# Asking for the filters' weight slices one step earlier in a two-block transformer kernel

## The edit

`Hyena.w3(g, n)` waits until the low part of the slice before has been made, and issues the DMA of slice n. It was called at the head of each pass of GpSimd's loop, just ahead of the part that needs the slice. Now slice 1 is asked for in the stage before, right after slice 0 was read, and in pass n slice n + 2 is asked for right after slice n + 1 was read. Buffers, semaphores and the work itself stay the same.

```diff
@@ -1514,6 +1514,7 @@
             Hyena.rows(g, 0)
             S5Prep.keep(g, "e", 3)
             Hyena.w3_low(g, 0)
+            Hyena.w3(g, 1)
             g.wait_ge(pre_kept, 48 + 64)
             g.wait_ge(pre_kept_e, 64)
             g.dma_start(ar(B_TAB, 8 * 512), ins["hy_dft"][:, 0:8 * 512]).then_inc(dft_in, 16)
@@ -1702,10 +1703,11 @@
             for j in range(2, 6):
                 Paired.weight_low(g, 4 + j)
             for n in range(5):
-                Hyena.w3(g, n + 1)
                 if n % 2:
                     Hyena.rows(g, n // 2 + 1)
                 Hyena.w3_low(g, n + 1)
+                if n < 4:
+                    Hyena.w3(g, n + 2)
                 for j in (6, 7):
                     Paired.weight_low(g, 4 + 4 * n + j)
                 add_abs(n + 1)
```

## What the kernel has to compute

```python
def hyena_filters(L, w1, b1, w2, b2, w3, freq):
    ...
    hdn = jnp.sin(fr * (hdn @ w2.astype(f32) + b2.astype(f32)))
    h = (hdn @ w3.astype(f32)).reshape(L, HY_ORDER, 2, HY_WIDTH)
    ...
    h = h * decay[:, None, None, :]
    h = h / (jnp.sum(jnp.abs(h), axis=(0, 2), keepdims=True) + EPS)
    zero = jnp.zeros((1, HY_ORDER, HY_WIDTH), f32)
    return jnp.concatenate([h[:, :, 0], zero, h[:0:-1, :, 1]], axis=0)

def fft_long_conv(z, kfull):
    L = z.shape[1]
    zf = jnp.fft.rfft(z, n=2 * L, axis=1)
    kf = jnp.fft.rfft(kfull, n=2 * L, axis=0)
    return jnp.fft.irfft(zf * kf[None], n=2 * L, axis=1)[:, :L]

def hyena_mixer(u, conv_w, conv_b, w1, b1, w2, b2, w3, freq, skip):
    L = u.shape[1]
    uc = short_conv3(u, conv_w, conv_b)
    v, x1, x2 = jnp.split(uc, HY_ORDER + 1, axis=-1)
    k = hyena_filters(L, w1, b1, w2, b2, w3, freq)
    z = v.astype(jnp.float32)
    for o, gate_o in enumerate((x1, x2)):
        z = gate_o.astype(jnp.float32) * (fft_long_conv(z, k[:, o]) + skip[o].astype(jnp.float32) * z)
    return z.astype(u.dtype)
```

## The kernel as it stood

| | |
|---|---|
| measured, median of 3 | 4242.09 us |
| the profiled execution's own time | 4237.29 us |
| its span | 4235.5 us |
| PE, matmul | 4016.1 us busy, 95% of the span |
| PEld, weight load | 3109.3 us, 73% |
| DVE | 2028.2 us, 48% |
| POOL | 1508.9 us, 36% |
| ACT | 1324.8 us, 31% |
| in 830 to 1520 us (690 us, around the stage `Hyena`) | PE 630.13, DVE 473.32, ACT 182.96, POOL 128.53 us busy; granted clock 0.96 |

### Its profile

One profiled execution on the slowest core, in us unless ns is written; L12 is line 12 of the kernel. 1 busy time (PEld: TensorE's weight loads), 2 busy tenths in 40 slices (PEclk: granted clock), 3 DMA queues, 4 the chain that ended last, 5 costly groups with the idle time before them and its releaser, 6 DMA issues.

```text
span 4235.5 us, 49877 instructions
## 1 busy us (share of the span) xinstructions
PE 4016.1 (95%) x19447; PEld 3109.3 (73%) x19447; DVE 2028.2 (48%) x2301; ACT 1324.8 (31%) x2004; POOL 1508.9 (36%) x889
## 2 busy tenths in 40 slices
PE   7999999899989889799999999989999899999998
PEld 5777874568777764678788888876666588888886
DVE  4264755766777664841633143224454653323322
ACT  3224540323222112321422232234554633223222
POOL 1535750222112010122444444434444534444443
PEclk8999999999999999999999999999999899999999
DMA  6110024422122133831233333330000033333333
GB/s 236 41 35 20 1 93 157 149 97 88 70 73 76 70 128 108 195 110 59 90 98 95 100 95 98 100 114 21 26 26 21 16 129 94 94 99 99 95 99 104
DMA packets 119062, 372.95 MB, mean 88 GB/s; under 512 B 18036, under 2 KB 33695, under 8 KB 115120
## 3 DMA queue, kind: packets, MB, share of 16 engines
q1 hardware_dynamic: 97808, 292.19, 22.3%
q0 software_dynamic: 13008, 60.30, 4.0%
q10 hardware_dynamic: 8080, 18.15, 1.2%
HBM read 330.18 MB, written 38.06 MB: 87 GB/s over the span
## 4 chain that ended last, share of the span: by engine, by line
PE 65%; issue 15%; POOL 8%; DVE 7%; ACT 2%; DMA 2%; SPq 1%; POOLq 0%; ACTq 0%; DVEq 0%
PE banks L279 22%; PE banks L3293 6%; POOL w_parts L264 6%; PE banks L700 5%; PE banks L1379 4%; PE banks L1790 4%; PE banks L1274 3%; PE banks L294 3%; PE banks L1015 2%; PE banks L1002 2%; PE banks L3367 2%; PE banks L3396 2%; PE banks L3383 1%; PE banks L1821 1%; DMA w_ring<-in_weights 1%
## 5 line engine op out<-in xcount | busy, mean ns | idle before, releaser
L264 POOL TENSOR_TENSOR w_parts<-w_ring,w_parts 128x1024 fp32r<-128x1024 f32 x344 | 842.7, 2451 | 1091.3 <-ACT w_parts L257 1089.1
L279 PE MATMUL banks<-x_high,w_parts 128*128 128x512 f32 x2944 | 912.7, 390 | 0.0
L257 ACT ACTIVATE w_parts<-w_ring 128x1024 fp32r<-128x1024 f32 x344 | 364.6, 1060 | 1281.6 <-PE banks L279 1273.8
L279 PEld LDWEIGHTS banks<-x_high,w_parts 128*128 128x128 f32 x2944 | 552.9, 188 | 117.0 <-issue 2.3
L279 PE MATMUL banks<-x_low,w_parts 128*128 128x512 f32 x1472 | 573.0, 389 | 0.0
L279 PE MATMUL banks<-hidden_high,w_parts 128*128 128x512 f32 x1600 | 481.9, 391 | 6.0 <-POOL w_parts L264 6.0
L3501 DVE TENSOR_TENSOR_SCAN arena<-arena,flags 128x128 f32<-128x128 f32 (+3 forms) x192 | 248.5, 1306 | 251.2 <-ACT arena L3442 249.2
L279 PEld LDWEIGHTS banks<-hidden_high,w_parts 128*128 128x128 f32 x1600 | 301.7, 189 | 70.7 <-POOL w_parts L264 6.8
L3182 DVE TENSOR_TENSOR hidden_high<-banks,gate_temps 128x512 f32 (+1 forms) x88 | 60.9, 692 | 573.2 <-PE banks L279 573.0
L279 PEld LDWEIGHTS banks<-x_low,w_parts 128*128 128x128 f32 x1472 | 276.5, 188 | 59.1 <-issue 1.9
L1379 PE MATMUL banks<-parts_b,w_ring_low 128*128 128x512 f32 x896 | 301.0, 403 | 12.5 <-DVE resid_low L397 7.6
(11 more groups left out here) (487 smaller groups left out, 6775.9 us busy)
## 6 DMA issues: line engine op xcount, KB each, us to landing
w_ring<-in_weights SPq DMA_DIRECT2D x480, 512.0 KB, 3.6
arena<-in_hy_dft SPq DMA_DIRECT2D x11, 1536.0 KB, 6.1
s_cl<-arena POOLq DMA_DIRECT2D x4, 1152.0 KB, 5.4
resid<-in_xT ACTq DMA_DIRECT2D x2, 2048.0 KB, 25.8
arena<-in_ev_w_out ACTq DMA_DIRECT2D x8, 512.0 KB, 4.8
resid<-in_xT POOLq DMA_DIRECT2D x2, 2048.0 KB, 12.7
arena<-in_fn_seq POOLq DMA_DIRECT2D x2, 2048.0 KB, 17.2
resid_spill<-resid POOLq DMA_DIRECT2D x1, 4096.0 KB, 13.6
```

The lines of the kernel that those rows point to most:

```text
L257: nc.scalar.activation(WP[:, g % 2, 0, :], WR[:, (g % RING) * TILE:(g % RING + 1) * TILE], ACT.Identity).then_inc(w_hi, 1)
L264: nc.gpsimd.tensor_tensor(WP[:, g % 2, 1, :], WR[:, (g % RING) * TILE:(g % RING + 1) * TILE], WP[:, g % 2, 0, :].bitcast(F32), ALU.subtrac ...
L279: mm = nc.tensor.matmul(PS[:, bank + h // H, :], w[a][:, k % KB, :], srcs[b][:, k, at + h:at + h + H], start=(first and i + q == 0), stop= ...
```

## Forecast, written ahead of the run

The prediction took a short loop through TensorE, ScalarE and VectorE to set the pace, broken twice by a late slice. 4242 - 15.3 (two stalls) - 4 (faster matmuls) gave about 4223 us, range 4217 to 4229.

## Measured

The kernel now needs 0.62% less time.

The changed kernel takes 4214.95 us, the median of 4 runs (4212.77 to 4224.41), against 4243.25 us for the kernel before in the same comparison (4240.22 to 4245.75). The ratio is 0.9938, with a 95% interval of 0.9921 to 0.9955: between 19 and 34 us less (28 us by the medians). The profiled execution is the slowest of the first four, 4224.41 us, with a span of 4222.6 us; the one before had 4235.5 us.

What follows compares the result with a forecast made beforehand.

Steps and rivals of the forecast that it cites:

- ScalarE idles on the transfer of a slice: Second mixer's filter units: ScalarE waits 12.46 us for a late-requested slice; TensorE stands 8.68 and 8.74 us at two places.
- What ends last then is VectorE's mixed block: At both stalls TensorE restarts after VectorE's mixed block: 7.6 and 7.7 us less, 15.3 in all; about 1.1 us wait stays.
- The slices of the other steps were already in time: Other slice requests gain nothing; the first early one adds about half a microsecond of GpSimd issue ahead of a table.
- The way to the other side: Tables, weight tiles or the store arrive no earlier, or the clock falls elsewhere: about 4243 us; within 0.2% given 0.06.
- About 4 us come back as faster matmuls behind the stalls: The 32 matmuls after each stall, 8.94 and 9.58 us, return towards the usual 7.07: about 4 of 4.4 us.

## Looking back

### Why the gain was found and its size only in part

The main cause of the shorter time is that two requests for a filter slice no longer stand, in GpSimd's order, behind the store of the mixed blocks (finished blocks of the mixer's output, which VectorE must first multiply by the gate). The copy of the slice then no longer holds up ScalarE, and TensorE, which depends on ScalarE and VectorE, no longer stands. With these two requests alone moved, the kernel took 4227.28 us against 4242.59 us (ratio 0.9959, interval 0.9946 to 0.9972), and both stalls of TensorE fell from 8.7 to 0.9 us; with only the other three moved it took 4245.84 us (ratio 1.0006, 0.9997 to 1.0016), and both stalls stayed.

- **ScalarE idles on the transfer of a slice, and VectorE and TensorE starve behind it.** Right. ScalarE's wait, 25.0 us in two, is gone with the change. The transfer itself was never slow, about 2.9 us from issue to landing before and after; it was asked for too late.
- **What ends last then is VectorE's mixed block; 7.6 and 7.7 us less, and about 1.1 us of wait stays at each place.** Right to 0.2 us. TensorE waits 0.94 and 0.92 us, so 7.74 + 7.82 = 15.56 us went, where 15.3 were forecast. What told it was not the length of the wait (8.7 us) but the next thing that TensorE would have met.
- **The slices of the other steps were already in time, and the first early request costs about half a microsecond of issue.** Right as to the gain: with those three requests alone moved no gain was measured. The issue took 0.55 to 0.57 us, and no loss by it is seen in the traces.
- **The way to the other side was that the time saved is taken back at the next meeting point, by tables, weight tiles or the store.** None of these took it back: 20.84 us were won from the start of the 48 matmuls ahead of each stall to the end of the second inverse behind it. But a collision that was not foreseen appeared: with no stall to hide in, GpSimd's residues run beside a VectorE operation and stretch it from 0.68 to 3.05 us. That puts 2.81 us of wait ahead of the first inverse transform. Little of it lasts: from TensorE's restart to the second inverse the places without a drop of the clock in the changed order took 40.30 us. With the old order and TensorE kept busy, where this wait was 0.43 to 0.45 us, it was 39.85 us.
- **About 4 us come back as faster matmuls behind the stalls.** This term was too small, and the forecast gave no cause for the slow matmuls; the runs show that it is the clock granted to TensorE after it has stood. The term was read from the 32 matmuls right behind each stall (1.9 + 2.5 us more than usual), with no more than a "perhaps" for later ones. The second inverse transform some 40 us later was slow as well before, 8.61 and 8.86 us in place of 7.07. With the stalls kept and TensorE given 36 matmuls with a thrown-away result in each, the kernel took 4235.9 us against 4242.59 us (ratio 0.9981, 0.9972 to 0.9989), about 8 us less (5 to 12). In its trace 7.3 us of that stand between TensorE's two restarts and the ends of the second inverses: that is the price of the clock at the two places. The changed kernel got 5.3 us of it back (20.84 - 15.56), as an inverse transform at one of the two places still ran at the low clock in each trace (8.83 in place of 7.14 us), and part of the collision stays. The Trainium skill, "TensorE: Matmul & The Clock Gate", section "HAM oscillation — how this bites in real kernels", tells of the same pattern, a wait for a transfer after which each burst begins at the lower clock. The granted clock here agrees: 0.56 and 0.50 in the 4 us behind a bare stall, 1.00 with TensorE kept busy.
- **4223 us, between 4217 and 4229.** The first comparison gave 4214.95 us, below that. Of the terms of the sum, the one that failed is the slow matmuls: 4 us, where 5.3 were won. But it does not carry the result out of the range: with the measured terms the sum is 4242.09 - 15.56 - 5.28 = 4221.25 us. The step that let the result fall outside is that the rest of the program was taken as fixed, with a term of nothing and a range of 6 us to each side. It isn't fixed. The kernel before alone spread over 16 us in 23 runs (4235.09 to 4251.44). One stretch of some 140 us ahead of the first place, in which TensorE has the same work in every kernel here, took 139.4 and 139.5 us at a granted clock of 0.98 and 0.99 in two traces, and 144.1 to 145.0 us at 0.95 to 0.96 in four, one of them of a kernel that is unchanged up to there. The first comparison's medians lie 28 us apart and the two places give 21; for the 7 us between no row is found, and their cause stays open. The mean granted clock does not settle it: 0.981 and 0.980 in the executions of 4212.77 and 4215.34 us, but 0.978 both in one of 4214.57 us and in two later ones of 4218.81 and 4219.81 us. The same kernel measured again took 4219.83 us against 4242.59 us (ratio 0.9950, 0.9936 to 0.9963), about 21 us less. That this second time lies near the forecast owes something to luck, since a scatter of several microseconds was not reckoned with.

### What to carry to other kernels

- A small load that is issued by an engine with other duties lands as late as the duty ahead of it. Ask for it as soon as its buffer has been read, above all when an in-order engine must take it before work that others wait for.
- To price a removed stall, find what would have stopped the engine next, and add the slow work behind the stall, also that which stands some tens of microseconds later. Filling the stall with idle matmuls measures the price of the clock by itself.
- When a stall goes, engines that used to take turns run side by side; look for operations that stretch.
- Before a part of a trace is laid to a change, look for it in the trace of a kernel that is unchanged up to that point: a loss of 5 us here stood in one trace of the changed kernel, was missing in its other one, and stood in the trace of a kernel without the change.

### What the runs showed that was not expected

- A stall of 8.7 us was followed by a second group of slow matmuls some 42 us later, behind a wait of only 3.0 us (8.61 and 8.86 us for 32). With TensorE kept busy in the stall, that group followed a wait of 2.2 to 2.3 us and took 7.17 us. In the changed kernel a wait of 2.81 us was followed by 8.83 us at one place (granted clock 0.57) and by 7.14 us at the other (1.00). In an earlier step, ahead of its second inverse transform, a wait of 2.09 us was followed by 7.17 us in the trace before (1.00) and by 8.86 us in the trace with TensorE kept busy in the later stalls (0.57). Waits of 2 to 3 us thus sometimes bring the clock down and sometimes not; what decides it was not tried.
- Twice 36 matmuls of 512 columns whose result is thrown away made the kernel about 8 us faster by the ratio, 6.7 us by the medians.
- Medians of the same kernel, taken at two times, lay 5 us apart (4214.95 and 4219.83 us), while the kernel before stood at 4243.25 and 4242.59 us.
